# Query and key projections of a streaming encoder layer by seven half-depth products for eight, in float32

## The diff under test

The product of the weights (queries beside keys) with the two halves of the tokens and the two halves of the depth is a product of two by two blocks. It is made of seven products of half the depth, where it was four sums of two. For each 128 columns of queries and keys (`j` of 0 to 3) the weights' factors are four blocks of the weights as they are, or sums of them made by VectorE; the tokens' sums are made once, ahead of the mixers. Three of the seven products go on in the bank where an earlier one stands. ScalarE copies four of them out, and VectorE adds the other three to what ScalarE wrote. The four weight sums of a `j` are made in the mixers of block `j`, and VectorE makes the additions ahead of its next wait for a mixer's bank.

The sums need room, so some loads come later: the attention's bias table after the mixers, the cached keys behind the weights of the output projection. The key weights are waited for ahead of all the queries, and both weight slots come free at the end of the seven products of the last `j`.

```diff
+        NEAR, FAR = slice(0, KD // 2), slice(KD // 2, KD)
+        QK_ORDER = (1, 5, 6, 3, 7, 2, 4)
+        QK_BEGINS = (1, 5, 2)
+        QK_ADDED = {3: 6, 7: 5, 2: 1}
...
-                for g, nm in ((G_Q, "q"), (G_K, "k")):
-                    landed(g)
-                    w = ring(g, WA)
-                    for n in range(8):
-                        j, half = n // 2, HALVES[n % 2]
-                        o = fill((nm, n), turn_bank())
-                        for k in range(KD):
-                            last = mm(o[:, 0:HALF], w[:, k, j * P:(j + 1) * P], hT[:, k, half], start=(k == 0), stop=(k == KD - 1))
-                            if k == KD - 1:
-                                done(last, (nm, n))
-                                result((nm, n))
+                landed(G_Q)
+                landed(G_K)
+                pe.wait_ge(S("token_sums"), 4)
+                for j in range(WA // P):
+                    at = slice(j * P, (j + 1) * P)
+                    wq, wk, ws = ring(G_Q, WA)[:, :, at], ring(G_K, WA)[:, :, at], wsum[:, j % 2]
+                    factors = {1: (wq[:, NEAR], hT[:, NEAR, HALVES[0]]), 5: (ws[:, 0], xs12[:, 0]), 6: (ws[:, 1], xs12[:, 1]),
+                               3: (ws[:, 2], hT[:, FAR, HALVES[1]]), 7: (ws[:, 3], xs3[:, :, :]),
+                               2: (wq[:, FAR], hT[:, FAR, HALVES[0]]), 4: (wk[:, FAR], xs4[:, :, :])}
+                    for n in QK_ORDER:
+                        o = fill(("qk", j, n), turn_bank())
+                        w, x = factors[n]
+                        if n in (5, 6, 3, 7):
+                            pe.wait_ge(S("weight_sums"), 4 * j + (5, 6, 3, 7).index(n) + 1)
+                        for k in range(KD // 2):
+                            last = mm(o[:, 0:HALF], w[:, k], x[:, k], start=(k == 0 and n in QK_BEGINS), stop=(k == KD // 2 - 1),
+                                      skip_group_check=n not in QK_BEGINS)
+                            if k == KD // 2 - 1:
+                                done(last, ("qk", j, n))
+                                result(("qk", j, n))
                             if k % 2:
                                 yield
                         turn += 1
...
-            filled(sp, ("xT", NT - 1, 1))
-            load(stage[:, :, 0:WA], cache_k[0, 0].rearrange("(c p) h d -> p c (h d)", p=P), "cached_k_in")
-
-            last_use = {G_B: ("bk", 1), G_XBC: ("xbc", 3, 1), G_OG: ("ogz", NT - 1), G_Q: ("q", 7), G_K: ("k", 7),
+            last_use = {G_B: ("bk", 1), G_XBC: ("xbc", 3, 1), G_OG: ("ogz", NT - 1), G_Q: ("qk", 3, 2), G_K: ("qk", 3, 4),
                         G_V: ("v", NT - 1), G_WO0: ("wo", NT - 1, 0), G_WO1: ("wo", NT - 1, 1)}
             for g in (G_Q, G_K, G_V, G_WO0, G_WO1):
                 filled(sp, last_use[g - NSLOT])
                 src = (w_in[0, :, groups[g][0]:groups[g][0] + WA] if g <= G_V
                        else w_out[0, :, (g - G_WO0) * 512:(g - G_WO0 + 1) * 512])
                 load(ring(g, 512), src.rearrange("(k p) c -> p k c", p=P), f"w{g % NSLOT}_in")
+            load(stage[:, :, 0:WA], cache_k[0, 0].rearrange("(c p) h d -> p c (h d)", p=P), "cached_k_in")
...
                 inv_rms(A_YS, A_YR, 2, r, "ssd_mean", i + 1, "ssd_rms")
                 inv_rms(A_GS, A_GR, HB, r, "gla_mean", i + 1, "gla_rms")
+            filled(pool, ("qk", WA // P - 1, 4))
+            src = bass.AP(tensor=relpos_d.tensor, offset=0, ap=[[1, P], [384, HA], [1, 2 * P]])
+            g.dma_start(bias[:, :, :], src).then_inc(S("bias_in"), 16)
...
@@ -1527,16 +1552,19 @@
             moved = [0]
 
             def move(key):
-                nm, n = key
+                nm, n = key[0], key[-1]
+                if nm == "qk" and n in QK_ADDED:
+                    return
                 full(act, key)
                 o = bank[fills[key][0]]
-                if key == ("q", 0):
+                if key == ("qk", 0, 1):
                     act.wait_ge(S("rev_out"), 16)
-                if key == ("k", 0):
+                    act.wait_ge(S("states_out"), 16 * 2)
+                if key == ("qk", 0, 5):
                     act.wait_ge(S("gla_b"), NT)
-                if nm in ("q", "k"):
-                    dst, sc = (qT, DH ** -0.5) if nm == "q" else (kT, 1.0)
-                    free(a(dst[:, n // 2, HALVES[n % 2]], o[:, 0:HALF], ACT.Copy, scale=sc), key)
+                if nm == "qk":
+                    dst, half, sc = {1: (qT, 0, DH ** -0.5), 6: (qT, 1, DH ** -0.5), 5: (kT, 1, 1.0), 4: (kT, 0, 1.0)}[n]
+                    free(a(dst[:, key[1], HALVES[half]], o[:, 0:HALF], ACT.Copy, scale=sc), key)
                     return
...
+            def token_sum(out, a, b):
+                v.tensor_tensor(out, a, b, ALU.subtract).then_inc(S("token_sums"), 1)
+
+            drained(dve, ("xT", NT - 1, 0))
+            drained(dve, ("xT", NT - 1, 1))
+            dve.wait_ge(S("zeroed"), 1)
+            token_sum(xs12[:, 0], hT[:, NEAR, HALVES[1]], hT[:, NEAR, HALVES[0]])
+            token_sum(xs3[:, :, :], hT[:, FAR, HALVES[1]], hT[:, NEAR, HALVES[1]])
+            dve.wait_ge(S("token_sums"), 1)
+            token_sum(xs12[:, 1], hT[:, FAR, HALVES[1]], xs12[:, 0])
...
             link(v.tensor_copy(lmask[:, 7, :], ident[:, :]))
+            dve.wait_ge(S("token_sums"), 3)
+            token_sum(xs4[:, :, :], hT[:, FAR, HALVES[0]], xs12[:, 1])
...
+            def weight_sum(j, n):
+
+                at = slice(j * P, (j + 1) * P)
+                wq, wk, ws = ring(G_Q, WA)[:, :, at], ring(G_K, WA)[:, :, at], wsum[:, j % 2]
+                if j == 0 and n == 0:
+                    filled(dve, ("cst", 1))
+                    dve.wait_ge(S(f"w{G_Q % NSLOT}_in"), w_done(G_Q))
+                    dve.wait_ge(S(f"w{G_K % NSLOT}_in"), w_done(G_K))
+                if j >= 2:
+                    filled(dve, ("qk", j - 2, (5, 6, 3, 7)[n]))
+                if n in (1, 2):
+                    dve.wait_ge(S("weight_sums"), 4 * j + n)
+                a, b, op = ((wk[:, NEAR], wk[:, FAR], ALU.add), (ws[:, 0], wq[:, NEAR], ALU.subtract),
+                            (wq[:, FAR], ws[:, 1], ALU.subtract), (wq[:, NEAR], wk[:, NEAR], ALU.subtract))[n]
+                v.tensor_tensor(ws[:, n], a, b, op).then_inc(S("weight_sums"), 1)
+
+            began = {key: n for n, key in enumerate(fills)}
+            adds = [(key, n) for key, n in behind if key[0] == "qk" and key[2] in QK_ADDED]
+            added_up = [0]
+
+            def add_product(key):
+
+                _, j, n = key
+                drained(dve, ("qk", j, QK_ADDED[n]))
+                o = full(dve, key)
+                dst, half, sc = {3: (qT, 1, DH ** -0.5), 7: (kT, 1, 1.0), 2: (qT, 0, DH ** -0.5)}[n]
+                x = dst[:, j, HALVES[half]]
+                free(v.scalar_tensor_tensor(out=x, in0=o[:, 0:HALF], scalar=sc, in1=x, op0=ALU.mult, op1=ALU.add), key)
+
+            def full_mix(key):
+
+                while added_up[0] < len(adds) and adds[added_up[0]][1] <= began[key]:
+                    add_product(adds[added_up[0]][0])
+                    added_up[0] += 1
+                return full(dve, key)
...
                 def select(n):
-                    o = full(dve, ("lev", i, n))
+                    o = full_mix(("lev", i, n))
...
                 select(len(lev) - 1)
-
-                o = full(dve, ("csrow", i))
+                if i < WA // P:
+                    weight_sum(i, 0)
+                    weight_sum(i, 1)
+
+                o = full_mix(("csrow", i))
...
+                if i < WA // P:
+                    weight_sum(i, 2)
+                    weight_sum(i, 3)
+                o = full_mix(("gkv", i))
...
+            while added_up[0] < len(adds):
+                add_product(adds[added_up[0]][0])
+                added_up[0] += 1
+            filled(dve, ("qk", WA // P - 1, 4))
             dve.wait_ge(S("bias_in"), 16)
 
             link(v.memset(bias[0:P // 2, :, 0:P // 2], NEG))
```

More of the change, by code:

```diff
@@ L112, in encoder_layer @@
         mixT, mixT_at, e = sb("mixT", [P, KD, TOK])
-        cso, _, e = sb("conv_state_out", [4, 2, CH], at=mixT_at)
-        sto, _, e = sb("ssd_state_out", [PC, 2, 2 * P], at=e)
+        xs12, _, e = sb("token_sums_1_2", [P, 2, KD // 2, TOK // 2], at=mixT_at)
         assert e <= mixT_at + 4 * WA // P * TOK
@@ L120, in encoder_layer @@
         assert e <= mixT_at + 4 * KD * TOK
-        stage, stage_at, _ = sb("stage", [P, 2, D])
+        stage, stage_at, stage_end = sb("stage", [P, 2, D])
+        xs3, _, e = sb("token_sum_3", [P, KD // 2, TOK // 2], at=stage_at)
+        sto, _, e2 = sb("ssd_state_out", [PC, 2, 2 * P], at=stage_at + 4 * (D + WA))
+        assert e <= stage_at + 4 * (D + WA) and e2 <= stage_end
         mixer_at = place[0]
@@ L150, in encoder_layer @@
         assert e <= down_end
+        wsum, _, e = sb("weight_sums", [P, 2, 4, KD // 2, P], at=down_at)
+        assert e <= down_end
```

(57 more changed lines are left out.)

## What the kernel has to compute

```python
proj = h @ w_in                      # h: 576 x 1024, w_in: 1024 x 3092, float32
offsets = np.cumsum(IN_SPLIT)[:-1].tolist()
aq, ak, av, bq, bk, bv, bglr, bog, cz, cxbc, cdt = jnp.split(proj, offsets, axis=-1)
q, k, v = heads(aq, H_A), heads(ak, H_A), heads(av, H_A)     # 8 heads of 64
att = band_attention_prompt(q, k, v, rel_table)              # or _sample, with cached k and v
...                                  # gated linear attention (GLA) and Mamba-2 (SSD) by blocks
mixed = jnp.concatenate([att, gla_out, ssm_out], axis=-1)
return mixed @ w_out, ...
# then residual, norm, router and a mixture of 16 gated experts, final norm
```

## The kernel as it stood

| what | before |
| --- | --- |
| time, median of 3 runs | 565.69 us |
| span of the profiled execution | 565.4 us |
| TensorE matmul busy in the span | 534.0 us (94%) |
| VectorE busy in the span | 268.3 us (47%) |
| TensorE busy in 100 to 140, 140 to 180, 180 to 220 us | 39.92, 40.00, 40.00 us of 40 |
| VectorE busy in the same stretches | 30.34, 29.71, 22.30 us |
| ScalarE busy in the same stretches | 15.95, 11.74, 10.50 us |
| TensorE's share of the chain that ended last | 93% |

### Its profile

One profiled execution on the slowest core, in us unless ns is written; L12 is line 12 of the kernel. 1 busy time (PEld: TensorE's weight loads), 2 busy tenths in 40 slices (PEclk: granted clock), 3 DMA queues, 4 the chain that ended last, 5 costly groups with the idle time before them and its releaser, 6 DMA issues.

```text
span 565.4 us, 8744 instructions
## 1 busy us (share of the span) xinstructions
PE 534.0 (94%) x3220; PEld 296.8 (52%) x3220; DVE 268.3 (47%) x813; ACT 163.5 (29%) x441; POOL 99.6 (18%) x133
## 2 busy tenths in 40 slices
PE   3999999999999999999999999996999999999982
PEld 2877774556888876444555556554333333333320
DVE  1242455777777654434456564364452232312127
ACT  5412254333333221233444343212111121111213
POOL 4000002434232321100000000101122222221113
PEclk9999999999999999999999999995899999999997
DMA  8933006004003100580654020656499999998464
GB/s 301 367 86 120 30 2 223 0 2 150 0 2 109 41 2 2 189 323 20 225 183 170 1 113 37 190 239 223 113 415 380 395 374 374 373 376 325 101 192 171
DMA packets 38319, 98.10 MB, mean 173 GB/s; under 512 B 8703, under 2 KB 10930, under 8 KB 38246
## 3 DMA queue, kind: packets, MB, share of 16 engines
q1 hardware_dynamic: 30392, 78.25, 37.8%
q0 software_dynamic: 3984, 11.48, 7.7%
q10 hardware_dynamic: 3902, 7.82, 3.9%
HBM read 84.99 MB, written 16.55 MB: 180 GB/s over the span
## 4 chain that ended last, share of the span: by engine, by line
PE 93%; DVE 2%; issue 1%; ACT 1%; DMA 1%; SPq 0%; POOL 0%; DVEq 0%; POOLq 0%; ACTq 0%
PE bank L1006 16%; PE bank L606 11%; PE bank L898 10%; PE bank L499 8%; PE bank L1029 8%; PE bank L621 5%; PE bank L592 5%; PE bank L514 3%; PE bank L695 3%; PE bank L843 2%; PE bank L862 2%; PE bank L988 2%; PE bank L826 2%; PE bank L505 1%; PE bank L882 1%
## 5 line engine op out<-in xcount | busy, mean ns | idle before, releaser
L1006 PE MATMUL bank<-gate_up,expert_xT 128*32 128x512 f32 x384 | 74.8, 623 | 0.0
L606 PE MATMUL bank<-hT,weight_ring 128*128 128x288 f32 x256 | 70.5, 412 | 0.0
L1006 PE MATMUL bank<-weight_ring,expert_xT 128*32 128x512 f32 x384 | 67.8, 603 | 0.7 <-issue 0.7
L898 PE MATMUL bank<-weight_ring,mixT 128*128 128x512 f32 x128 | 60.0, 602 | 0.0
L606 PEld LDWEIGHTS bank<-hT,weight_ring 128*128 128x128 f32 x256 | 46.9, 190 | 12.0 <-issue 1.5
L1303 POOL TENSOR_TENSOR small<-small 128x1 f32<-128x1 f32 (+5 forms) x25 | 19.9, 798 | 174.4 <-DVE small L1869 174.3
L499 PE MATMUL bank<-hT,weight_ring 128*128 128x288 f32 x192 | 47.3, 407 | 0.6 <-ACT gla_v L1487 0.6
L1029 PE MATMUL bank<-down,expert_hiddenT 128*32 128x512 f32 x312 | 43.8, 595 | 0.9 <-ACT expert_hiddenT L1790 0.9
L499 PEld LDWEIGHTS bank<-hT,weight_ring 128*128 128x128 f32 x192 | 36.2, 190 | 10.9 <-issue 1.1
L1006 PEld LDWEIGHTS bank<-weight_ring,expert_xT 128*32 128x32 f32 x384 | 16.9, 111 | 35.1 <-issue 33.7
L898 PEld LDWEIGHTS bank<-weight_ring,mixT 128*128 128x128 f32 x128 | 22.5, 190 | 21.2 <-issue 20.6
(11 more groups left out here) (357 smaller groups left out, 849.4 us busy)
## 6 DMA issues: line engine op xcount, KB each, us to landing
down<-in_exp_w_down SPq DMA_DIRECT2D x13, 1024.0 KB, 20.1
weight_ring<-in_w_in SPq DMA_DIRECT2D x5, 2048.0 KB, 8.5
gate_up<-in_exp_w_gate SPq DMA_DIRECT2D x16, 512.0 KB, 13.3
gate_up<-in_exp_w_up SPq DMA_DIRECT2D x16, 512.0 KB, 14.8
weight_ring<-in_exp_w_gate SPq DMA_DIRECT2D x16, 512.0 KB, 13.9
weight_ring<-in_exp_w_up SPq DMA_DIRECT2D x16, 512.0 KB, 15.7
weight_ring<-in_w_out SPq DMA_DIRECT2D x2, 2048.0 KB, 8.0
down_ring<-in_exp_w_down SPq DMA_DIRECT2D x3, 1024.0 KB, 21.1
```

Of the source, the lines that this page charges most:

```text
L606: last = mm(o[:, 0:HALF], w[:, k, j * P:(j + 1) * P], hT[:, k, half], start=(k == 0), stop=(k == KD - 1))
L898: last = mm(bank[3][0:ROWS[i], 0:512], mixT[:, k, T0[i]:T0[i] + ROWS[i]], ring(G_WO0 + hf, 512)[:, k, :], start=(k == 0), stop=(k == KD - 1))
L1006: last = mm(o[t, :], xgT[:, q % 2, k, t], w[:, k], start=(k == 0), stop=(k == KD - 1))
```

## A guess before measuring

TensorE was taken to bound this part: 8.8 us of matmuls removed, 6.9 us of it arriving at the first softmax, less 3 us of new waits, about 4 us gained; 562 us predicted, range 557 to 569 us.

## On the chip

Slower: a run takes 0.79% more time than it did.

The kernel takes 570.22 us (median of 4 runs, 570.09 to 570.70) where the kernel before took 565.66 us in runs beside it: the ratio is 1.0079, 95% interval 1.0064 to 1.0093. The median is 4.6 us longer. The time of an execution is 1.6 to 1.9 us above its span in every run that lists both, so the profiled execution of before (span 565.4 us) was one of its longer ones, and the two spans lie only 3.0 us apart.

The account below looks back on a forecast made before the run.

Parts of the forecast that it names:

- The step that failed at the mixers' end: Where mixers end: first transposition of weights moves from 247.2 to near 240.3 us, so 6.9 of the 8.8 us arrive.
- block of 7.13 us of value projection: At the mixers' end: eight steps of value projection have moved into the mixers, so this solid TensorE block disappears.
- The sum: Mixers' end to attention: 6.9 us of the 8.8 arrive, less 3 us of waits, about 4 us.
- The waits in the mixers: In the mixers: 3 us of new TensorE waits, from VectorE's longer chain, banks needed sooner and late adds.
- The size of the saving: Query and key matmuls: one eighth removed, 224 records for 256, 61.7 us for 70.5, 8.8 us less.
- The slower side: In the mixers: banks freed in order hold TensorE, VectorE's 17 us pass into their length, 569 us; chance 0.24 slower.
- the twelve adds: VectorE in the mixers: additions from PSUM over 288 elements, about 0.46 us each; some come late behind the SSD part.
- The half-depth matmuls: Query and key products in the mixers: matmuls keep their shape, so each costs the same.
- The four token sums: VectorE early on: about 1.5 us each, falling into its 11.5 us of idle time and costing nothing.
- The sixteen weight sums: VectorE inside the mixers: sums over 512 elements, about 0.7 us each; with the additions some 17 us.
- The bias table: Behind the mixers: now loaded there, it lands at about 237.9 us, when stores stop holding VectorE.

## Review

### Why the prediction was wrong

It forecast 562 us (557 to 569) and 0.66 for faster; the kernel takes 570.22 us, 4.6 us longer than the 565.66 us of the kernel before.

**The main cause.** The removed matmuls were filler. The change made a new chain that TensorE has to wait for and laid bare another that the filler had hidden, and the long wait in either was followed by a stretch at TensorE's lower clock. The new chain is an add on VectorE that a PSUM bank waits for: TensorE stood 2.72 us and its next eight records took 3.90 us for 2.1. With those adds alone placed earlier the kernel took 566.08 us, 4.1 us less. The hidden one is ScalarE's chain between the last mixer block and the first scores: TensorE stood 3.12 us, and the next eight records took 5.40 us for 3.70. With the same share of matmuls left out of the kernel before and no work added at all, this wait of 3.12 us was there as well, and the kernel took 564.55 us, 1.3 us less than before; with eight of ScalarE's stores taken off that chain too it took 560.86 us. The stores removed from the whole kernel before changed nothing (566.16 us against 565.91 us).

**The step that failed at the mixers' end** was that 6.9 us of the saving arrive there. It took the block of 7.13 us of value projection as removable, let TensorE start the first scores at once, and named VectorE, held by stores until 237.9 us, as what is waited for next. In fact TensorE waits ahead of the scores until ScalarE has copied the last results of the mixers. In the kernel before that ended 4.2 us ahead of the scores (238.53 and 242.70 us), which was all that could be gained there without changing ScalarE's chain. With the matmuls left out and nothing else, the scores did come 4.1 us earlier, and the lower clock took 3.0 us of that back. VectorE was not what held TensorE: with ScalarE's stores gone the wait was 1.68 us, both where VectorE was ready at 232.7 us and where the bias table kept it from going on until 239.22 us. The sum had a slip as well: 3 us of softmax from 237.9 us end at 240.9 and not at 240.3 us, which makes 6.3 us and not 6.9.

**The waits in the mixers** were put at 3 us. They came to 4.8 us, and the lower clock added 1.8 us that the sum did not have at all. Banks that are needed again after half the matmuls were rightly named for two of the three, but adds behind VectorE's run account for only one, the longest (2.72 us); it stood behind two weight sums, 1.3 us, and the mixer's tail. The wait of 1.26 us was for a copy on ScalarE that stood behind four stores of 1.74 us, and the one of 0.83 us for a weight sum. With twelve of sixteen weight sums left out the kernel took 566.28 us, and the mixers' part from the first product on was 4.8 us shorter than in the change as made; with all the sums left in and only the adds earlier it was 3.9 us shorter. So most of it hung on where the work stood in VectorE's order.

**The size of the saving** was put at 8.8 us, an eighth of the 70.5 us of the query and key matmuls. Their line is busy 63.1 us after, of which 1.8 us is the lower clock: 9.2 us less. But the filler that moves up costs more in its new place. The eight value steps that stood in one block now stand in pieces between the mixers' matmuls, and where no lower clock falls on them the 64 value records take 31.8 us for 30.3. From the first query product to the second scores it was 114.5 us before and is 119.2 us after. That holds 7.9 us of waits (4.8 and 3.1) and 3.5 us of lower clock (1.8 and 1.7), so without them the stretch is 6.8 us shorter, not 8.8. With the matmuls left out and nothing added it is 7.9 us shorter by the same sum. What takes the other 1.1 us in the change is not shown.

The slower side had been named, at a chance of 0.24, and its 569 us lies close to the 570.22 us, but that is in part luck: it had TensorE wait at most of the twelve adds, where one add made it stand 2.72 us, and it had neither ScalarE's chain nor the lower clock.

**The clock** was the term that was left out altogether: 1.8 us behind the first wait and 1.7 us behind the last, 3.5 us in all. The Trainium skill, in "TensorE: Matmul & The Clock Gate", section "HAM oscillation — how this bites in real kernels", describes a kernel in which each wait for data is followed by matmuls at the lower clock. The traces here agree for the two long waits, 2.72 and 3.12 us: 0.66 of full speed in the 5 us behind either, where the kernel before had 1.00. Behind the 1.68 us that was left with the stores gone it was 1.00.

**What held.** The half-depth matmuls keep their duration (406 ns, the median of both kernels). The four token sums took 1.36 us each, fell into VectorE's idle time and cost nothing that shows: the products began at 131.48 us, before at 132.24 us, and two executions can differ by that much. The sixteen weight sums took 0.68 us each and the twelve adds 0.45 us, against estimates of 0.7 and 0.46 us. The bias table, loaded behind the mixers, landed at about 243.4 us and not at 237.9, but did not hold the attention up: VectorE began on the first scores 0.3 us after TensorE had made them (245.65 and 245.40 us).

The page "Perfetto Trace Analysis" of the Trainium skill, section "Optimizing Tensor Performance", advises rotating independent groups of matmuls through different banks so that copying one out overlaps the next. Here two banks took turns, and one product of 1.9 us of matmuls was not enough to cover an add that began 4.6 us after its product was complete.

### What to carry to other kernels

Work that fills the time between small steps does not give its own duration when it is removed: what is behind it moves up until it meets the next chain (here an eighth of the query and key matmuls left out gave 1.3 us). Before pricing such a saving, look in the trace for the last wait that the filler hides, and how much earlier that wait ended (here 4.2 us). When an in-order engine frees a bank, place its instruction where the product is complete in time, not at the next convenient wait: moving three adds was worth 4.1 us. And price every new wait of TensorE of a few microseconds with the lower clock that may come behind it (here 1.7 to 3.0 us behind a wait of 3.12 us).

### What the runs showed of the hardware

- Waits of 2.72 us and 3.12 us of a TensorE that had been busy without a break were followed by matmuls at the lower level of the clock, 1.2 GHz: eight 288-column records took 3.90 us for 2.10 behind the first, eight 512-column records 5.40 to 6.36 us for 3.70 behind the second. Behind waits of 0.51, 0.83, 0.96, 1.26 and 1.68 us the profiled executions kept full speed.
- This is not the same in every execution of one kernel. The kernel with the matmuls left out took 564.1 to 565.4 us at a mean granted clock of 0.971, 562.2 and 562.7 us at 0.974, and 560.54 us at 0.983.
- Issuing a store took ScalarE's queue 0.4 us (four in 1.74 us) to 0.7 us (two in 1.38 us), and its copies stood behind that. With the eight stores gone, the wait ahead of the first scores fell from 3.12 to 1.68 us.
